# Down products of a feed-forward stage as two halves of 64 rows, with one PSUM bank per half

## The diff under test

In the down units `product` gives way to `product_halves`: each matmul over 128 rows becomes two over 64 rows, the lower partitions into one bank, the upper into another (6 and 4, or 7 and 5). The three kinds of product come tile by tile. VectorE adds the two banks to `H` one after the other, with a wait in between, in all places where it added one.

```diff
+            def down_add(k, name):
+                tt(H[:, k, :], H[:, k, :], PB[6 + k % 2][:, :], ALU.add).then_inc(*D.inc())
+                dve.wait_ge(*D.latest)
+                tt(H[:, k, :], H[:, k, :], PB[4 + k % 2][:, :], ALU.add).then_inc(*D.inc(name))
...
                 for k in range(KT):
                     dve.wait_ge(sems["w_used"], AT[f"down{n}a"] + 2 * (k + 1))
-                    tt(H[:, k, :], H[:, k, :], PB[6 + k % 2][:, :], ALU.add).then_inc(*D.inc("half_h"))
+                    down_add(k, "half_h")
...
+            def product_halves(banks, lhs, rhs, start, stop):
+                for k in range(KT):
+                    (lh, ll), (rh, rl) = lhs(k), rhs(k)
+                    for n, (w, x) in enumerate(((lh, rl), (ll, rh), (lh, rh))):
+                        for half, bank in enumerate(banks):
+                            r = slice(64 * half, 64 * half + 64)
+                            ins = pe.matmul(bank[:, :], w[r], x[r], start=start and k == 0 and n == 0, stop=stop and k == KT - 1 and n == 2)
+                return ins
...
-                        product(PB[6 + m][:, :], w, lambda k: (MAH[:, g * KT + k, :], MAL[:, g * KT + k, :]), g == 0, g == 1)\
+                        product_halves((PB[6 + m], PB[4 + m]), w, lambda k: (MAH[:, g * KT + k, :], MAL[:, g * KT + k, :]), g == 0, g == 1)\
                             .then_inc(sems["w_used"], 1)
...
-                for b in (6, 7):
+                for b in (4, 5, 6, 7):
                     free[b] = ("norm_h", RES[nxt] + KT)
```

More of the change, by code:

```diff
@@ L1067, in split_residual @@
                         dve.wait_ge(sems["w_used"], AT[unit] + per * (k + 1))
-                        tt(H[:, k, :], H[:, k, :], PB[bank(k)][:, :], ALU.add).then_inc(*D.inc("norm_h"))
+                        if n == N_MIX1:
+                            down_add(k, "norm_h")
+                        else:
+                            tt(H[:, k, :], H[:, k, :], PB[bank(k)][:, :], ALU.add).then_inc(*D.inc("norm_h"))
                     if k:
@@ L1452, in _ @@
                     dve.wait_ge(sems["w_used"], AT["down0b"] + 2 * (k + 1))
-                    tt(H[:, k, :], H[:, k, :], PB[6 + k % 2][:, :], ALU.add).then_inc(*D.inc("norm_h"))
+                    down_add(k, "norm_h")
                 if k:
```

## What the kernel has to compute

```python
def first_block(...):
    ...
        hn = rms_norm(h, norm_mlp_w[l])
        h = h + jnp.square(jax.nn.relu(hn @ w_up[l])) @ w_down[l]
    return rms_norm(h, norm_final_w)

def squared_relu_mlp(n, w_up, w_down):
    return jnp.square(jax.nn.relu(n @ w_up)) @ w_down

def second_block(...):
    ...
        h = h + squared_relu_mlp(rmsnorm(h, g_ffn[layer]), w_up[layer], w_down[layer])
    return h
```

## Where the time went without the edit

| | |
|---|---|
| time, median of 3 runs | 2151.69 us (2149.65 to 2153.6) |
| span of the profiled execution | 2148.0 us |
| mean granted TensorE clock | 0.998 of full speed |
| TensorE busy | 2097.8 us (98%) |
| weight loads (PEld) busy, beside the matmuls | 1702.0 us (79%) |
| VectorE busy | 927.5 us (43%) |
| GpSimd busy | 1413.8 us (66%) |
| share of TensorE in the chain that ended last | 92% |
| share of VectorE in it | 4% |
| one fp32r matmul 128x128 by 128x512 (line 1786), 2352 of them | mean 389 ns |

### One profiled run, no edit

The page is one execution under the profiler, slowest core; times in us unless marked ns, Lnnn a source line. Parts: engine busy times, 40 slices in busy tenths (PEclk is TensorE's granted clock), DMA queues, the critical chain, the costliest instruction groups (busy, mean ns, idle before and its releaser), DMA issues.

```text
span 2148.0 us, 32792 instructions
## 1 busy us (share of the span) xinstructions
PE 2097.8 (98%) x13144; PEld 1702.0 (79%) x13144; DVE 927.5 (43%) x1481; ACT 569.0 (26%) x1205; POOL 1413.8 (66%) x1642
## 2 busy tenths in 40 slices
PE   8999889999999999999999999999999989999999
PEld 6777788788888888767777888888777778888887
DVE  7987655434220122469996320121255654200210
ACT  3134433223210121224344220121145552200200
POOL 8975226846777787755543877777764429777775
PEclk9999999999999999999999999999999999999999
DMA  5222113323333333322211333333322213333333
GB/s 187 89 79 62 31 34 110 98 60 116 91 98 98 98 98 96 89 61 66 64 58 50 98 98 97 93 95 97 98 69 60 69 50 92 96 97 98 98 98 98
DMA packets 52754, 184.32 MB, mean 86 GB/s; under 512 B 7824, under 2 KB 7952, under 8 KB 52496
## 3 DMA queue, kind: packets, MB, share of 16 engines
q1 hardware_dynamic: 52336, 181.43, 28.2%
q10 hardware_dynamic: 288, 1.11, 0.2%
HBM read 180.42 MB, written 2.10 MB: 85 GB/s over the span
## 4 chain that ended last, share of the span: by engine, by line
PE 92%; DVE 4%; issue 1%; ACT 1%; POOL 1%; DMA 1%; SPq 0%; ACTq 0%; DVEq 0%; POOLq 0%
PE PB L1781 25%; PE PB L1782 24%; PE PB L1786 24%; PE PB L1767 12%; PE PB L1935 2%; DVE AR L1037 2%; PE PB L1856 2%; PE PB L1770 2%; ACT AR L535 1%; PE PB L1820 1%; PE PB L1823 1%; PE PB L1821 1%; DMA W<-weights_in 1%; POOL WL L526 1%; DVE AR L1040 0%
## 5 line engine op out<-in xcount | busy, mean ns | idle before, releaser
L526 POOL TENSOR_TENSOR WL<-W,WH 128x256 fp32r<-128x256 f32 x1304 | 1052.6, 838 | 27.2
L1782 PE MATMUL PB<-AR_r,WL 128*128 128x512 f32 x2352 | 916.8, 390 | 0.0
L522 POOL TENSOR_SCALAR WH<-W 128x1024 fp32r<-128x1024 f32 x326 | 357.4, 1096 | 685.2 <-DMA W<-weights_in 685.2
L1786 PE MATMUL PB<-AR_r,WH 128*128 128x512 f32 x2352 | 581.4, 389 | 0.0
L1782 PEld LDWEIGHTS PB<-AR_r,WL 128*128 128x128 f32 x2352 | 442.2, 188 | 95.2 <-issue 4.8
L1786 PEld LDWEIGHTS PB<-AR_r,WH 128*128 128x128 f32 x2352 | 441.2, 188 | 93.6 <-issue 2.2
L1781 PE MATMUL PB<-HN_r,WH 128*128 128x512 f32 x1184 | 473.7, 400 | 2.3 <-POOL WL L526 2.2
L1781 PE MATMUL PB<-AR_r,WH 128*128 128x512 f32 x1168 | 456.0, 390 | 0.2 <-POOL WL L526 0.2
L535 ACT ACTIVATE AR<-AR 128x512 f32<-128x512 f32 (+4 forms) x268 | 156.1, 621 | 764.8 <-DVE AR L1040 669.5
L1040 DVE SCALAR_TENSOR_TENSOR AR<-PB,AR 128x512 f32<-128x512 f32 (+3 forms) x157 | 101.5, 647 | 461.8 <-PE PB L1786 413.0
L1037 DVE TENSOR_TENSOR H<-H,PB 128x512 f32<-128x512 f32 x80 | 55.0, 687 | 527.1 <-PE PB L1786 510.5
(11 more groups left out here) (123 smaller groups left out, 1304.9 us busy)
## 6 DMA issues: line engine op xcount, KB each, us to landing
W<-weights_in SPq DMA_DIRECT2D x326, 512.0 KB, 3.6
H<-x_in SPq DMA_DIRECT2D x8, 512.0 KB, 6.7
h_out<-H SPq DMA_DIRECT2D x8, 256.0 KB, 4.6
C<-constants_in SPq DMA_DIRECT2D x3, 512.0 KB, 4.6
H<-mem_in ACTq DMA_DIRECT2D x1, 1024.0 KB, 8.0
C<-constants_in SPq DMA_DIRECT2D x1, 800.0 KB, 12.4
V<-vectors_in SPq DMA_DIRECT2D x1, 640.0 KB, 11.0
C<-constants_in SPq DMA_DIRECT2D x1, 544.0 KB, 4.5
```

The lines of the kernel that those rows point to most:

```text
L522: pool.tensor_scalar(WH[:, u % RING, :], w, 1.0, 1.0, ALU.mult, ALU.mult).then_inc(sems["w_round"], 1)
L526: low = pool.tensor_tensor(WL[:, u % RING, part], w[:, part], WH[:, u % RING, part].bitcast(F32), ALU.subtract)
L1782: pe.matmul(out, ll, rh, start=False, stop=False)
L1786: ins = pe.matmul(out, lhs(k)[0], rhs(k)[0], start=False, stop=stop and k == KT - 1)
```

## Expected

The prediction took TensorE to set the time in the down units (92% of the chain of waits). Halves at parity added nothing and second adds about 2 us: 2151.7 + 2, predicted 2153 us, range 2124 to 2172.

## On the chip

Change in run time: +0.23%.

| | before | after |
|---|---|---|
| time, median | 2151.64 us (10 runs) | 2157.23 us (10 runs) |
| ratio, 95% interval | | 1.0023 [1.0015, 1.0031] |
| span of the profiled execution | 2148.0 us | 2154.4 us |
| TensorE busy, matmuls | 2097.8 us, 13144 | 2101.2 us, 15448 |
| weight loads busy | 1702.0 us | 1700.3 us |

What follows compares the result with a forecast made beforehand.

Steps and rivals of the forecast that it cites:

- A pair costs what a full matmul cost: Down units: two 64-row halves run side by side at one full matmul's pitch, about 0.226 us; parity on TensorE.
- The fixed part: Down-unit matmuls: about 13 ns each not going with columns; hiding 10 ns gives back 23 us, about 2129; faster 0.33.
- Two banks at full rate or two loads cost more per pair: Down-unit pairs: 5 ns more than a full matmul, 12 us in all, about 2165 us; slower 0.30.
- The second adds cost about 2 us: VectorE's second add of 0.69 us: under idle time except at three stage ends, at most 0.75 us each.
- The passages: Between full and half matmuls in TensorE's stream: the forecast's sum had no term for them.
- the rows inside that burst: Float32 matmuls elsewhere: eight of 64 rows end after 1.99 us, eight of 128 need 3.60; pairs follow at 0.43.
- The likeliest of its three cases: Whole kernel: time within 0.2% of before, chance 0.37.
- The slower case: Whole kernel slower, chance 0.30; strongest way 5 ns more per down-unit pair, 12 us in all, about 2165 us.

## Afterwards

### Why the prediction was right in its mechanism and short by a term

The main cause of the outcome: giving the down products as two halves of 64 rows leaves TensorE's rate unchanged, and the cost lies in two small things beside it. Each of 11 passages between full and half matmuls loses 0.25 us, 2.7 in all, and VectorE's second add loses 0.7 us at each of the three stage ends, 2.2 in all. Against these stand two waits of 0.25 us that the kernel before had at stage ends and that no longer come on top, 0.5 less. Together the traces have 4.4 us of the 4.9 measured (2151.64 to 2157.23 us, ratio 1.0023 [1.0015, 1.0031]).

- **A pair costs what a full matmul cost: right.** The forecast read this from float32 pairs elsewhere in the kernel. After the change a pair of fp32r halves follows another at 0.227 us, the pitch of a full matmul before: 384 pairs in a row take 86.97 us, and so do 384 full matmuls in the same trace. It is the running side by side that does it: with all lower halves of a unit first and the upper ones behind them, the kernel took 2540.35 us, and single 64-row matmuls followed at 0.23 us. The Trainium skill says under "TensorEngine Tiling (Array Packing)", Key Properties, that different tiles can load weights and multiply in parallel; the trace agrees, with two loads and two matmuls starting together.
- **The fixed part isn't hidden: right.** The forecast put at one in three a gain of 23 us, if two halves hid 10 ns of the 13 in a matmul that, by its estimate from products of 256 and 512 columns, don't go with the columns. They hid none, at the same 0.227 us.
- **Two banks at full rate or two loads cost more per pair: not so.** This was the forecast's way to the slower side, at 5 ns a pair; the equal pitch leaves no room for it. When every second down unit went back to 128 rows, with half of the pairs left, the time rose to 2179.12 us instead of falling.
- **The second adds cost about 2 us: right.** The forecast had them under idle time but for at most 0.75 us at each of the three stage ends. The pairs of adds follow 7.0 to 9.5 us of idle time. Where a stage ends, the wait for the last of them made the unit behind it longer by 0.64 and 0.65 us, and the end of the kernel came 0.72 later. With 128-row products put back and each finished bank added twice, the same three places lost 2.2 us, and the kernel took 1.0015 [1.0006, 1.0024] of before.
- **The passages: the step that failed.** The sum had 2 us for the adds, and no term for going from 128-row to 64-row matmuls and back. In the trace the first load of the other kind doesn't run ahead of its matmul, two steps take 0.32 and 0.33 us instead of 0.227, and with the slightly longer ones behind them a passage loses 0.25 us. The times bear this out: with halves and full units in turn there were 96 passages instead of 11, the kernel took 26.0 us more than before (22.6 to 29.3), and (26.0 - 4.9) / 85 = 0.25. The Trainium skill states under the same Key Properties that changing the tiling mode, not just the tile, drains TensorE. The 0.32 and 0.33 us steps at every change of kind agree with a break in the stream. But a short wait among full matmuls, before the change, lost the same 0.25 us, so the traces show what a break costs, and not what of it a drain is.

The trace of before held that term. In its timeline the first load of the float32 halves stands with the same idle time, while the first load of 128-row float32 behind fp32r has none and comes ahead of its matmul at 107.42. So the number of rows makes the difference there, and not the type:

```profile
91.80 0.19 PEld L1786 LDWEIGHTS PB<-AR_r,WH 128*128 128x128 f32 x1
92.34 0.30 PEld L1767 LDWEIGHTS PB<-AR,V 64*128 64x128 f32 x4 [0.35 <-issue]
...
107.19 0.42 PEld L1767 LDWEIGHTS PB<-AR,V 128*128 128x128 f32 x2
```

The forecast looked at the rows inside that burst and not at the step into it. With 11 x 0.25 us the sum would have been 2156 us. The forecast time of 2153 us was 4 us short and within its range. The likeliest of its three cases, no more than 0.2%, was narrowly missed. The slower case came, to which it gave 0.30, but not through the 5 ns a pair that it had in mind. That the forecast still came so close is in part luck: there are no more than 11 passages. About 0.5 us of the 4.9, and the 1 us over the account in the two kernels that had one part each (the halves with one add 3.4 us by the ratio, full products with two adds 3.2, both 2.2 in the traces), stay inside the intervals. Their cause is open.

### What to carry to other kernels

Here a product that already filled 128 rows gained nothing from being cut in two: side by side the halves took the time of one, 5.4 us a unit, and one behind the other nearly the time of two, 9.4. Where row halves are used for another reason, keep matmuls of one kind together, since every change of kind cost 0.25 us here, as much as a short break in the stream for another reason. And count what the second bank does to the adds at the ends of stages, where nothing hides them. In reading a trace for such a change, look at the step into a burst as well as at the pitch within it.

### What the runs showed of the hardware that was not expected

With one row half of a unit behind the other, the first four matmuls of the next half ran beside the last four of the one before: from 2392.91 us on eight started within 0.81 us, and a unit lost 3.99 us where strict order would lose 5.44. By the starts of the records, the matmul that closes a unit began at 2393.59, behind three of the next unit (2392.92, 2393.26 and 2393.48). So TensorE started matmuls on the free rows ahead of earlier ones of the other half.

The slowing after a break outlasts it. After a passage the steps are 0.32, 0.33, 0.235, 0.234 us and so on, until the eleventh; after a wait of the kernel before, among matmuls of one kind, they were 0.34, 0.34, 0.236 and 0.228. Either way the stream lost 0.25 us, more than the 0.1 us of the first long step.
